# One bias row of a hybrid decoder layer: eight TensorE products replaced by a VectorE sum and one product, with the evacuations around it moved

**Trace summary.** One profiled execution on the slowest core, in us unless ns is written; L12 is line 12 of the kernel. 1 busy time (PEld: TensorE's weight loads), 2 busy tenths in 40 slices (PEclk: granted clock), 3 DMA queues, 4 the chain that ended last, 5 costly groups with the idle time before them and its releaser, 6 DMA issues.

```text
span 478.2 us, 8381 instructions; the slowest of 8 cores (476.9 to 478.2 us)
## 1 busy us (share of the span) xinstructions
PE 445.0 (93%) x3168; PEld 398.1 (83%) x3168; DVE 361.4 (76%) x604; ACT 267.9 (56%) x522; POOL 130.2 (27%) x73
## 2 busy tenths in 40 slices
PE   6799899999999999997999989999999999899992
PEld 4377769997777877775889889999999999899991
DVE  2788858697899888887758657888877777788923
ACT  2734419983577566657355555666666666634411
POOL 2343030000000000000324322555555555454533
PEclk9999899999999999999999999999999999999997
DMA  8999913585553786663816414465555556589902
GB/s 224 331 337 337 297 65 132 148 255 214 203 195 133 218 238 205 217 224 122 273 58 203 140 46 133 146 184 196 179 178 178 182 188 197 166 233 325 296 1 88
DMA packets 26216, 91.88 MB, mean 192 GB/s; under 512 B 3136, under 2 KB 4416, under 8 KB 26048
## 3 DMA queue, kind: packets, MB, share of 16 engines
q1 hardware_dynamic: 26176, 91.35, 59.2%
HBM read 90.29 MB, written 1.05 MB: 191 GB/s over the span
## 4 chain that ended last, share of the span: by engine, by line
PE 57%; DVE 26%; ACT 6%; DMA 4%; issue 4%; SPq 1%; DVEq 1%; POOL 0%; ACTq 0%; POOLq 0%
PE ps L510 36%; PE ps L781 9%; DVE stage L1134 6%; PE ps L494 3%; DMA stage<-wada 3%; DVE ring L1163 2%; DVE ring L1147 2%; DMA stage<-wu 2%; PE ps L642 1%; DVE pFI L1218 1%; ACT ring L845 1%; DVE WP L1155 1%; DVE SM L1357 1%; PE ps L760 1%; DVE ZB L1256 1%
## 5 line engine op out<-in xcount | busy, mean ns | idle before, releaser
L417 POOL TENSOR_TENSOR ring<-stage,ring 128x1024 fp32r<-128x1024 f32 x34 | 97.3, 2862 | 249.1 <-ACT ring L815 248.7
L510 PE MATMUL ps<-H,ring 128*128 128x258 f32 (+3 forms) x1248 | 157.5, 288 | 1.8 <-DVE H L1492 1.2
L510 PEld LDWEIGHTS ps<-H,ring 128*128 128x128 f32 x1248 | 155.0, 189 | 3.5 <-issue 2.7
L815 ACT ACTIVATE ring<-stage 128x1024 fp32r<-128x1024 f32 x80 | 81.9, 1052 | 33.0 <-DMA stage<-wu 21.8
L494 PE MATMUL ps<-WP,ring 128*128 128x512 f32 x408 | 98.2, 396 | 1.9 <-DVE WP L1155 1.8
L494 PEld LDWEIGHTS ps<-WP,ring 128*128 128x128 f32 x408 | 75.4, 188 | 19.9 <-issue 3.7
L1147 DVE TENSOR_TENSOR ring<-stage,ring 128x1024 fp32r<-128x1024 f32 x46 | 58.5, 1272 | 10.9 <-ACT ring L815 7.0
L781 PE MATMUL ps<-HID,ring 128*128 128x256 f32 x528 | 62.0, 279 | 2.2 <-DVE HID L1521 1.3
L781 PEld LDWEIGHTS ps<-HID,ring 128*128 128x128 f32 x528 | 61.4, 188 | 2.8 <-DVE HID L1521 1.5
L1134 DVE SCALAR_TENSOR_TENSOR stage<-stage,CT 128x1024 f32<-128x1024 f32 x32 | 46.9, 1464 | 2.9 <-DMA stage<-wada 0.5
L1088 ACT ACTIVATE cv<-ps,PARS 128x256 f32<-128x256 f32 x44 | 24.1, 558 | 18.9 <-PE ps L510 18.4
(11 more groups left out here) (242 smaller groups left out, 581.2 us busy)
## 6 DMA issues: line engine op xcount, KB each, us to landing
stage<-wu SPq DMA_DIRECT2D x86, 512.0 KB, 4.8
stage<-wada SPq DMA_DIRECT2D x48, 512.0 KB, 6.3
stage<-xc SPq DMA_DIRECT2D x13, 512.0 KB, 5.6
stage<-xt SPq DMA_DIRECT2D x13, 512.0 KB, 5.9
W<-wfi SPq DMA_DIRECT2D x4, 512.0 KB, 16.3
KEPT_X<-xc SPq DMA_DIRECT2D x3, 512.0 KB, 8.9
XR<-xr SPq DMA_DIRECT2D x1, 1032.0 KB, 12.0
out<-M SPq DMA_DIRECT2D x4, 256.0 KB, 2.4
```

The lines of the kernel that those rows point to most:

```text
L417: pool.tensor_tensor(lo, raw(it), hi.bitcast(fp32), ALU.subtract).then_inc(s["lo_p"], 1)
L510: ins = mm(ps[:, bank(it), 0:n], w[:, a, k, :], rhs(z, k), start=(k == 0 and not a and not z), stop=(k == KD - 1 and z == 1))
L815: act.activation(next(halves_of(it)), raw(it), ACT.Copy).then_inc(s["hi_w"], 1)
```

**Starting point.**

| what | value |
|---|---|
| time, median of 3 runs | 482.05 us (480.96 to 484.05) |
| the profiled execution's own time | 479.96 us |
| its span (slowest core; all cores 476.9 to 478.2) | 478.2 us |
| busy share: TensorE, VectorE, ScalarE, GpSimd | 93%, 76%, 56%, 27% |
| granted TensorE clock, mean over the eight cores | 0.980 to 0.987 |
| granted clock, 50 to 58 us, and 58 to 109 us | 0.79, 1.00 |
| TensorE busy, 58 to 109 us | 51.0 of 51 us |
| VectorE busy, 58 to 64 us, and 109 to 224 us | 0.0 of 6 us, 99.4 of 115 us |
| ScalarE, 256 columns out of PSUM (line 1088), mean of one | 0.558 us |

**Task.**

```python
mod = c_act @ w_ada[l] + b_ada[l]
sh1, sc1, gt1, sh2, sc2, gt2 = jnp.split(mod[:, None, :], 6, axis=-1)
h = rms_norm(x, g_pre_mix[l]) * (1.0 + sc1) + sh1
hq, hf, hi, hgate, pv, aq, ak, av = jnp.split(h @ w_in[l], IN_SPLITS, axis=-1)
o_a = hgrn2_mixer(hq, hf, hi, hgate, lb_all[l], hg_norm[l])   # recurrence over all earlier tokens
o_b = pool_mixer(pv, pool_w[l], pool_scale[l])
o_c = sink_swa_attention(aq, ak, av, attn_sinks[l])
mix = jnp.concatenate([o_a, o_b, o_c], axis=-1) @ w_out[l]
x = x + gt1 * rms_norm(mix, g_post_mix[l])
# then the gated convolutional MLP on x
```

**Change tried.** The shift times w_fi is summed over the eight k-blocks on VectorE into BSUM (one multiplication and seven multiply-adds of 128x512, each behind the one before), and one product of ones with BSUM sums it over the partitions. That product moves behind unit 2, with two one-column products that give the forget half of the row along the partitions (fb). The main pieces are evacuated by ScalarE without bias, between the high parts of units 3 and 4. The forget bias is added as ScalarE copies the transposes, the values' bias by two VectorE additions. SHB goes away.

```diff
@@ GpSimd
-            pool.wait_ge(s["bias_mm"], 1)
+            pool.wait_ge(s["bias_sum"], KD)
             pool.memset(ZR[:], 0.0).then_inc(s["zr_zero"], 1)
@@ TensorE
-            pe.wait_ge(s["sh_rep"], 1)
             pe.wait_ge(s["mod_done"], 2 * KD)
-            for k in range(KD):
-                ins = mm(ps[:, 7, :], SHB[:, k, :], W32[:, k, :], start=(k == 0), stop=(k == KD - 1))
-            ins.then_inc(s["bias_mm"], 1)
             for u in range(2, U_OUT):
                 in_unit(u)
                 if u == 2:
+                    pe.wait_ge(s["bias_sum"], KD)
+                    mm(ps[:, 7, :], ones[:], BSUM[:], start=True, stop=True).then_inc(s["bias_mm"], 1)
+                    for j in range(2):
+                        ins = mm(ps[:, 6, F_BIAS + j:F_BIAS + j + 1], BSUM[:, j * P:j * P + P], ones[:, 0:1], start=True, stop=True,
+                                 skip_group_check=True)
+                    ins.then_inc(s["f_bias"], 1)
                     pe.wait_ge(s["f_main"], MAINP)
@@ ScalarE
-            high(0)
-            high(1)
-            for u in range(2, 6):
+            for u in range(4):
                 high(u)
+            act.wait_ge(s["r_done"], 3)
+            for p in range(MAINP):
+                it, r = ("x", p), slice(0, min(P, MAIN - p * P))
+                mm_done(act, it)
+                act.activation(FZ[r, p, :], ps[r, bank(it), 0:256], ACT.Copy, scale=rsp[r, p:p + 1]).then_inc(s["f_main"], 1)
+                act.activation(V[r, p, :], ps[r, bank(it), 256:512], ACT.Copy, scale=rsp[r, p:p + 1]).then_inc(s["i_main"], 1)
+                act.wait_ge(s["f_main"], p + 1)
+                act.wait_ge(s["i_main"], p + 1)
+                act.sem_inc(*taken(it))
+            high(4)
+            high(5)
...
-            act.wait_ge(s["bias_mm"], 1)
+            act.wait_ge(s["bias_sum"], 2)
             evac(U_Q, Q[:, 0, ext], "q_evac")
             evac(U_Q + 1, Q[:, 1, ext], "q_evac")
+            act.wait_ge(s["f_bias"], 1)
+            step(act.activation(fb[:], ps[:, 6, F_BIAS:F_BIAS + 2], ACT.Copy))
             act.wait_ge(s["f_tr"], 1)
-            step(act.activation(F[:], ps[:, 4:6, 0:MAIN], ACT.Copy))
+            for j in range(2):
+                step(act.activation(F[:, j, :], ps[:, 4 + j, 0:MAIN], ACT.Identity, bias=fb[:, j:j + 1]))
@@ VectorE
-            V_.tensor_copy(SHB[:], AB[:, 0, 1, :].unsqueeze(2).to_broadcast([P, KD, P])).then_inc(s["sh_rep"], 1)
-
             low(2)
+            for n, k in enumerate(BIAS_ORDER):
+                if n == 0:
+                    ts(BSUM[:], W32[:, k, :], AB[:, 0, 1, k:k + 1], None, ALU.mult).then_inc(s["bias_sum"], 1)
+                else:
+                    dve.wait_ge(s["bias_sum"], n)
+                    stt(BSUM[:], W32[:, k, :], AB[:, 0, 1, k:k + 1], BSUM[:], ALU.mult, ALU.add).then_inc(s["bias_sum"], 1)
             low(3)
             dve.wait_ge(s["bias_mm"], 1)
             V_.tensor_copy(bias_fi[:], ps[:, 7, :]).then_inc(s["bias_ready"], 1)
             dve.wait_ge(s["bias_ready"], 1)
-            dve.wait_ge(s["r_done"], 3)
-            for p in range(MAINP):
-                it, r = ("x", p), slice(0, min(P, MAIN - p * P))
-                mm_done(dve, it)
-                stt(FZ[r, p, :], ps[r, bank(it), 0:256], rsp[r, p:p + 1], bias_fi[r, 0:256], ALU.mult, ALU.add).then_inc(s["f_main"], 1)
-                stt(V[r, p, :], ps[r, bank(it), 256:512], rsp[r, p:p + 1], bias_fi[r, 256:512], ALU.mult, ALU.add)\
-                    .then_inc(s["i_main"], 1)
-                dve.wait_ge(s["f_main"], p + 1)
-                dve.wait_ge(s["i_main"], p + 1)
-                dve.sem_inc(*taken(it))
+            dve.wait_ge(s["i_main"], MAINP)
+            tt(V[:, 0:2, :], V[:, 0:2, :], bias_fi[:, 256:512].unsqueeze(1).to_broadcast([P, 2, 256]), ALU.add)
+            step(tt(V[0:CH, 2, :], V[0:CH, 2, :], bias_fi[0:CH, 256:512], ALU.add))
```

More of the change, by code:

```diff
@@ L133 @@
 EARLY = 4
+F_BIAS = 500
+BIAS_ORDER = (3, 4, 2, 0, 1, 5, 6, 7)
 PV_AFTER = sum(BANK[it] == PV_BANK for it in BANK if it[0] == "x" or it[1] < U_OUT)
@@ L171, in hymba_core @@
         nsinks = sb("nsinks", [P, AH // 2])
+        fb = sb("fb", [P, 2])
         PW = sb("PW", [P, 2, P])
@@ L235, in hymba_core @@
         W32 = sb("W32", [P, KD, 512], fp32, at)
-        SHB = sb("SHB", [P, KD, P], fp32, at)
+        BSUM = sb("BSUM", [P, 512], fp32, at)
         CREP = sb("CREP", [P, KD, P], fp32, at)
@@ L277, in hymba_core @@
         names += [f"fi_loaded{i}" for i in range(4)] + [f"kept{i}" for i in range(KEPT)]
-        names += """c_exp c_rep c_mm ct_ready mod_done ab_ready sh_ready sh_rep consts zr_zero aq_zero fi_hi fi_lo bias_mm bias_ready hi_x hi_w lo_x lo_k lo_y lo_v lo_p split_done
+        names += """c_exp c_rep c_mm ct_ready mod_done ab_ready sh_ready f_bias consts zr_zero aq_zero fi_hi fi_lo bias_sum bias_mm bias_ready hi_x hi_w lo_x lo_k lo_y lo_v lo_p split_done
           sq_done r_done act_steps dve_steps pool_steps sq_x stat_mm rb_ready r_mm xn_ready h_hi h_ready
```

**Effect.** Run time went down by 0.76%.

The changed kernel takes 478.76 us (median) against 482.49 us for the kernel before, both of five runs taken together. The ratio is 0.9924, with a 95% interval from 0.9896 to 0.9951: 3.7 us faster, with 2.4 to 5.0 us inside the interval. The profiled execution has a span of 476.8 us (all cores 475.5 to 476.8 us).

What follows compares the result with a forecast made beforehand. TensorE was taken to set the pace between 58 and 109 us: its 5.7 us gain, less about 1.2 us leaked at unit 8, leaves about 4.5 us, so 482.05 - 4.5 = 477.5 us, range 475.3 to 481.3 us.

Steps and rivals of the forecast that it cites:

- The mechanism: Between 58 and 109 us TensorE never idles and sets the pace; products removed there let the VectorE-bound slots begin earlier.
- The main cause: On TensorE, eight bias products (6.87 us) give way to one product (0.86 us) and two one-column products (0.3 us).
- The gain of TensorE: Up to the end of the transposes, TensorE gains 6.87 - 0.86 - 0.3 = 5.7 us if its inputs follow.
- just in time: VectorE's sum, begun at 56.65 us, ends by 62.65 us, before unit 2 ends on TensorE at 62.91 us.
- The price of the eight steps together: VectorE's sum: eight steps of at most 0.75 us each, from 56.65 to 62.65 us, in time it stood idle before.
- The leak: At unit 8, VectorE's low part comes 3.5 to 4 us earlier against TensorE's 5.7 us, stalling TensorE about 1.2 us.
- the room: ScalarE's six evacuations, about 0.5 us each, fit into the 4.55 us in which it waited for weights.
- The slots passed the gain on: About 4.5 us stay and pass on into the slots, whose VectorE work is unchanged.
- The way to a slower kernel: Sum steps take 1.3 us, TensorE waits some 4 us, its clock halves over units 3 to 5: about 488 us; chance 0.09.

**Why the prediction was nearly right.**

The prediction said 477.5 us, 4.5 us below the kernel before; measured were 478.76 us, and a gain of 3.7 us (2.4 to 5.0 us). The mechanism was right; two of its steps came out smaller than said, and a loss at the end was not foreseen.

**The main cause stands.** The kernel is faster because TensorE, which never idled in this stretch, was relieved of eight fp32 products (6.87 us) for one product and two one-column ones (0.87 and 0.34 us). With eight products of the same size put back idle, all else as changed, the kernel took 1.0081 times as long as the kernel before (1.0046 to 1.0116) instead of 0.9924 times (0.9896 to 0.9951).

**The gain of TensorE was sized right where nothing waits, and is smaller where the sum is late.** 5.7 us were predicted up to the end of the transposes (its 0.3 us for the one-column products came from no row; they took 0.34 us). With seven of the sum's eight steps left out it was 5.6 us; in the changed kernel it is 4.9 us (12.79 to 7.93 us from the end of unit 1). The failed step is "just in time": VectorE's sum was to end 0.26 us ahead of the end of unit 2, but TensorE waited 0.50 us for it, and the product behind the wait took 1.13 us instead of 0.87 us. The price of the eight steps together was right, 6.0 us (0.49 us for the first and 0.78 us from start to start for the others, each said to take at most 0.75 us). The slack was read on core 5, whose granted clock was a mean of 0.79 between 50 and 58 us, so that unit 1 ended 2.63 us after VectorE began the low part of unit 2. On the seven cores at 1.00 (2.4 GHz) in that stretch it ended 1.4 us after, as on core 2 of the kernel before (timeline: unit 1, the copy into SHB, the low parts of units 2 and 3):
```profile
50.21 5.57 PE L510 MATMUL ps<-H,early 128*128 128x260 f32 x42 [0.60 <-DVE early L1147]
53.80 0.69 DVE L1230 COPY SHB<-AB 128x1024 f32<-128x1024 f32 x1
54.40 2.59 DVE L1147 TENSOR_TENSOR ring<-stage,ring 128x1024 fp32r<-128x1024 f32 x2
```
The same working on core 2 gives an estimate of a sum 1.0 us late. A second oversight gave most of the difference back: the copy into SHB, which held the low part of unit 2 up by 0.6 us, goes away with the change, so there unit 1 ended 2.0 us after the low part began. That the wait was no longer than 0.50 us is in part luck. The two cores of the first changed trace, by the windows view of 50 to 58 us (length; busy us and instructions of TensorE, weight loads, VectorE, ScalarE and GpSimd; granted clock; DMA share; GB/s), first core 0 and then core 2:
```profile
50.00:58.00 8.00, 6.98 (x41) 6.71 (x42) 7.67 (x12) 5.16 (x10) 0.00 (x0) 0.79 0.94 305
...
50.00:58.00 8.00, 7.38 (x52) 6.87 (x53) 7.65 (x11) 4.55 (x9) 0.00 (x0) 1.00 0.95 305
```
Core 0, at 0.79, finds the sum ready; core 2, at 1.00, waits 0.50 us for it, as do all cores at 1.00 in this trace.

**The leak was foreseen, and mis-sized.** 1.2 us were to be lost in unit 8, because VectorE's low part for it would come only 3.5 to 4 us earlier than before, against TensorE's 5.7 us. Counted from the end of unit 1 it came 2.75 us earlier (29.3 to 26.55 us), and units 7 and 8 both waited: between the transposes and the first level's products 1.7 us were lost (20.08 to 21.82 us). VectorE was said to be 3 us ahead at the first earlier piece; it was 1.8 us ahead (14.9 to 13.1 us), as the bias row reaches it hardly earlier than before: the one product stands behind unit 2 and behind the sum, and VectorE's copy of the row begins as that product ends (63.88 and 63.98 us on core 2), 6.64 us after unit 1, before 6.91 us. That VectorE's queue is the cause is shown: with 2.7 us of its later work moved behind the low part of unit 9 the stretch fell to 20.18 us. So 3.05 us reach the slots, not 4.5 us.

**ScalarE had the room.** The six evacuations were to take 3 us of a 4.55 us wait for weights; they took 2.7 us, and 1.77 us of the wait were left. Without this part of the change, with the evacuations left to VectorE behind the bias row, TensorE waited 3.38 us for the transposes, ran units 3 to 5 at a lower clock (13.54 instead of 10.98 us), and reached the slots 1.3 us later than before any change. The Trainium skill, "Perfetto Trace Analysis", section "Optimizing Scalar/DVE Operations", says that handing some work to ScalarE may make sense when VectorE is saturated; this trace agrees, as VectorE, with the evacuations, was busy 7.41 of 8.00 us there (58 to 66 us) and kept TensorE waiting those 3.38 us.

**The slots passed the gain on**, as predicted: from their start to the first down product it was 295.2 and 295.6 us before (two traces), 295.4 and 294.4 us after, within the scatter of single cores (294.3 to 296.5 us).

**The last stretch was not foreseen.** The prediction put nothing there; from the first down product to the end all changed kernels take 75.2 to 75.4 us against 74.25 and 74.5 us. The down products run a little slower there (63 of them in 7.62 instead of 7.32 us) at a granted clock of 1.00 in both. Why is open; nothing of the change works there. From the end of unit 1 to the end of the span the two pairs of traces gain 2.3 and 3.2 us, at the lower end of the interval of the times. So the measured 3.7 us lie nearer to the 4.5 us said than the stretches do, and some of that nearness is luck.

**The way to a slower kernel did not come, but it exists.** A wait of some 4 us for the sum and a clock at half behind it were named as the danger; the steps of the sum took 0.78 us from one to the next, not 1.3 us, TensorE waited 0.50 us, and the granted clock stayed at 1.00 from 58 to 76 us. With the evacuations left behind the bias row it did wait, 3.38 us, and the clock did fall, to 0.50 from 68 to 72 us.

**What to carry to other kernels.**

Work taken from the engine that sets the pace is paid out only up to the next queue: here TensorE could give back 5.6 us, but VectorE, which had stood idle in that place, became the pace, and 3.05 us arrived. When a reduction moves to an idle engine, ask when its result reaches the consumer, not only whether the engine has the time: the bias row came to VectorE hardly earlier than before, so the evacuations, which can take their bias later, had to be cut loose from it. The Trainium skill, "Perfetto Trace Analysis", section "Optimization Strategy", says that the most contended engine can change over a kernel; here the chain of waits of the changed kernel changes hands three times within 30 us (VectorE to 62.71 us, TensorE to 70.41 us, VectorE to 83.90 us, then TensorE), where before it ran through TensorE alone. And a slack of a few tenths is read on several cores, for the slowest core of a profile may be the one with a lower clock in just that stretch.

**What the runs showed of the hardware.**

In the kernel that left the evacuations to VectorE, TensorE's granted clock was 0.50 (1.2 GHz) from 68 to 72 us, behind a wait of 3.38 us; behind waits of 0.34 to 0.64 us in the changed kernel it stayed at 1.00. This is the order seen in one execution; no run changed the wait alone.

A chain of fp32 steps of 128x512 on VectorE (SBUF in and out, each waiting for the one before) ran at 0.78 us from start to start, seven multiply-adds in 5.48 us; a plain addition of the same size took 0.69 us. The Trainium skill, "VectorE: DVE Perf Modes", section "The TRN2 errata — SBUF-src ops pay a fixed extra latency per instruction", gives 691 ns for an fp32 addition of 512 columns; the addition of the bias to V (0.69 us) agrees.

The pace of TensorE's 256-column products in a long stretch differed by some per cent between two kernels whose code there is the same, at the same granted clock: 63 in 7.30 to 7.32 us on every core in two executions of the kernel before, and in 7.62 us on every core in two of the changed one and in one of each of its four variants. So it goes with the program and not with the execution; what sets it is open.
